# Three edits to a hybrid encoder layer: two reordered steps in the trunk, and two loads split by rows

**Profile.** One profiled execution on the slowest core, in us unless ns is written; L12 is line 12 of the kernel. 1 busy time (PEld: TensorE's weight loads), 2 busy tenths in 40 slices (PEclk: granted clock), 3 DMA queues, 4 the chain that ended last, 5 costly groups with the idle time before them and its releaser, 6 DMA issues.

```text
span 1374.0 us, 17210 instructions
## 1 busy us (share of the span) xinstructions
PE 1320.8 (96%) x7493; PEld 705.1 (51%) x7493; DVE 466.8 (34%) x930; ACT 242.1 (18%) x474; POOL 81.8 (6%) x63
## 2 busy tenths in 40 slices
PE   9989999999999999999999998999999999999896
PEld 5668967669866344343443443434344343434432
DVE  5544463244323333324222233221313322233233
ACT  4352232341112211011110110101011010101112
POOL 0063100034300000000000000000000000000001
PEclk9999999999999999999999999999999999999999
DMA  9433511103775999999999999999999999999994
GB/s 384 171 138 123 166 33 63 56 7 146 234 298 210 371 427 432 432 431 429 430 428 435 429 428 431 429 433 428 432 434 428 430 430 430 433 429 431 424 427 181
DMA packets 46510, 457.88 MB, mean 333 GB/s; under 512 B 12320, under 2 KB 20512, under 8 KB 28384
## 3 DMA queue, kind: packets, MB, share of 16 engines
q1 hardware_dynamic: 46144, 456.48, 79.9%
q10 hardware_dynamic: 288, 0.26, 0.1%
HBM read 452.09 MB, written 4.64 MB: 332 GB/s over the span
## 4 chain that ended last, share of the span: by engine, by line
PE 70%; DMA 25%; DVE 3%; ACT 1%; issue 1%; ACTq 0%; DVEq 0%
PE ps L1298 31%; DMA sb_slots<-in_w_up_dram 17%; PE ps L800 9%; DMA sb_slots<-in_w_down_dram 8%; PE ps L668 4%; PE ps L1269 4%; PE ps L909 4%; PE ps L926 3%; PE ps L1178 3%; PE ps L641 3%; PE ps L1337 2%; DVE sb_h L2431 1%; PE ps L1042 1%; PE ps L1360 1%; DVE sb_xg L2360 1%
## 5 line engine op out<-in xcount | busy, mean ns | idle before, releaser
L1298 PE MATMUL ps<-sb_slots,sb_xg 128*64 128x512 f32 x2044 | 460.3, 603 | 20.1 <-DMA sb_slots<-in_w_up_dram 15.2
L1298 PEld LDWEIGHTS ps<-sb_slots,sb_xg 128*64 128x64 f32 x2044 | 142.7, 138 | 290.9 <-issue 261.1
L1298 PE MATMUL ps<-sb_slots,sb_hidT 128*64 128x512 f32 x992 | 219.3, 594 | 4.7 <-DMA sb_slots<-in_w_down_dram 4.7
L1298 PEld LDWEIGHTS ps<-sb_slots,sb_hidT 128*64 128x64 f32 x992 | 72.5, 137 | 138.2 <-issue 137.1
L2393 DVE TENSOR_TENSOR sb_hg<-ps,sb_biases 128x512 f32<-128x512 f32 x32 | 22.1, 691 | 289.5 <-PE ps L641 289.5
L2431 DVE TENSOR_TENSOR sb_h<-sb_h,ps 128x512 f32<-128x512 f32 x90 | 56.5, 683 | 104.4 <-PE ps L1337 104.3
L1269 PEld LDWEIGHTS ps<-sb_onehot,sb_xn 128*128 128x128 f32 x720 | 81.5, 192 | 12.2 <-issue 12.2
L1269 PE MATMUL ps<-sb_onehot,sb_xn 128*128 128x128 f32 x720 | 84.4, 277 | 0.0
L1803 ACT ACTIVATE sb_g_sb<-ps 128x512 f32<-128x512 f32 x32 | 19.2, 599 | 323.3 <-PE ps L1298 323.3
L2623 POOL TENSOR_TENSOR sb_outb<-sb_h,sb_fw 128x512 f32<-128x512 f32 x3 | 3.8, 1284 | 998.2 <-DVE sb_h L2508 998.2
L1812 ACT ACTIVATE sb_y_hi<-ps,sb_small 128x512 fp32r<-128x512 f32 x31 | 21.3, 688 | 216.1 <-PE ps L1298 216.1
(11 more groups left out here) (387 smaller groups left out, 1398.8 us busy)
## 6 DMA issues: line engine op xcount, KB each, us to landing
sb_slots<-in_w_down_dram SPq DMA_DIRECT2D x26, 4096.0 KB, 31.4
sb_slots<-in_w_gate_dram SPq DMA_DIRECT2D x25, 4096.0 KB, 35.0
sb_slots<-in_w_up_dram SPq DMA_DIRECT2D x17, 4096.0 KB, 34.2
sb_slots<-in_w_up_dram SPq DMA_DIRECT2D x29, 2048.0 KB, 30.3
sb_slots<-in_w_gate_dram SPq DMA_DIRECT2D x13, 2048.0 KB, 15.7
sb_ring<-in_w_cols_dram SPq DMA_DIRECT2D x11, 2048.0 KB, 8.3
sb_slots<-in_w_down_dram SPq DMA_DIRECT2D x9, 2048.0 KB, 34.8
sb_slots<-in_w_down_dram SPq DMA_DIRECT2D x6, 1024.0 KB, 19.6
```

The lines of the kernel that those rows point to most:

```text
L1298: last = mm(o, x(k), columns(kind if kind != "up1" or k >= 4 else "up", w, i, j), start=(k == 0), stop=(k == KT8 - 1))
```

**Old kernel.**

- time, median of 3: 1376.81 us (1376.28 to 1377.53)
- profiled execution: 1375.87 us, span 1374.0 us
- TensorE busy: 1320.8 us, 96% of the span
- VectorE, ScalarE, GpSimd busy: 466.8, 242.1, 81.8 us
- granted TensorE clock, 76 to 96 us / 96 to 160 us: 0.92 / 0.97
- transfer engines' busy share, 330 to 1180 us / 1180 to 1340 us: 0.95 / 1.00
- TensorE busy in the same two stretches: 825.41 of 850 us / 150.94 of 160 us

**Reference program.**

```python
# trunk: h = x + w_o( sum_i sigmoid(gate_i(xn)) * (branch_i(xn) @ w_br[rows_i]) ),  xn = RMSNorm(x)
proj = xn @ p['w_in']                       # all branch inputs and gates
...
def memory_kv(mem, mem_norm_w, w_mem_kv):   # the two memory blocks of 128 rows
    kv = rmsnorm(mem, mem_norm_w) @ w_mem_kv
    ...
def mem_attend(q, mk, mv):                  # scores, probabilities, values
    s = jnp.einsum('bthd,bmhd->bhtm', q.astype(jnp.float32), mk.astype(jnp.float32)) * (MEM_HEAD_DIM ** -0.5)
    p = jax.nn.softmax(s, axis=-1)
    return jnp.einsum('bhtm,bmhd->bthd', p, mv.astype(jnp.float32)).astype(q.dtype)
...
# experts: every expert's w_gate, w_up, w_down is 1024 x 1024 f32
((ul + 1.0) * (gl * jax.nn.sigmoid(SWIGLU_ALPHA * gl))) @ w_down[e] + b_down[e]
...
y = rmsnorm(h, final_norm_w)
```

**Patch.** ScalarE evacuates the second memory block before the Exp, Ln and Sigmoid of the decay gates instead of after them. VectorE scales the first tile's probabilities between the second and the third quarter of pair 1 instead of after both. The final weights, and tiles 0 and 1 of the first half of the last down matrix, are loaded as one transfer of 119 rows and one of 9 rows each; tiles 2 and 3 of that half become one transfer of their own. Counts of the waits follow.

```diff
+        SKEWED = (PIECES - 2,)
+        LOW_ROWS = 119
+
         def parts(q):
+            if q in SKEWED:
+                return 5
             return 2 if q in (6, 7, 9, 10) else int(signals(q))
...
+            def skewed_half(kind, expert, k, q):
+
+                for t in range(2):
+                    for rows in (slice(0, LOW_ROWS), slice(LOW_ROWS, P)):
+                        dma(slot(q)[rows, 1024 * t:1024 * t + 1024], weights[kind][expert, rows, 4 * k + t, :]).then_inc(piece_in[q % SLOTS], 16)
+                tiles_in(kind, expert, k, q, 2, 4)
...
                 if n == 24:
                     sp_.wait_ge(S["accrd"], 6 * max(BIAS_ROUND))
-                    dma(fw[:, :], A["final_norm_w"].partition_broadcast(P)).then_inc(S["rout_in"], 16)
+                    dma(fw[0:LOW_ROWS, :], A["final_norm_w"].partition_broadcast(LOW_ROWS)).then_inc(S["rout_in"], 16)
+                    dma(fw[LOW_ROWS:P, :], A["final_norm_w"].partition_broadcast(P - LOW_ROWS)).then_inc(S["rout_in"], 16)
...
             q = order("down", E - 1)
             sp_.wait_ge(S["used"], q + 1 - SLOTS)
-            half("down", E - 1, 0, q)
+            skewed_half("down", E - 1, 0, q)
...
             f(small[:, 108:112], hb[:, 0:4], ACT.Exp)
+            evacuate(PJ_MEM[1])
             act.wait_ge(S["ab"], 1)
             f(small[:, 128:140], small[:, 112:124], ACT.Exp, scale=-1.0).then_inc(S["abx"], 1)
             act.wait_ge(S["ab"], 2)
             f(small[:, 128:140], small[:, 128:140], ACT.Ln).then_inc(S["abx"], 1)
             f(small[:, 144:156], small[:, 88:100], ACT.Sigmoid).then_inc(S["abx"], 1)
-            evacuate(PJ_MEM[1])
...
             scores_max(0)
-            other_quarters(1, hT)
+            second_quarter(1, hT)
             scores_scaled(0)
+            third_quarter(1, hT)
             link(v.memset(qm[:, :], 0.0))
```

More of the change, by code:

```diff
@@ L348, in build @@
         PIECES = 6 * E
+        SKEWED = (PIECES - 2,)
+        LOW_ROWS = 119
         def parts(q):
+            if q in SKEWED:
+                return 5
             return 2 if q in (6, 7, 9, 10) else int(signals(q))
+        assert not any(is_whole(q) for q in SKEWED)
         LANDED = [16 * sum(parts(p) for p in range(q % SLOTS, q + 1, SLOTS)) for q in range(PIECES)]
@@ L2049, in fourth_quarter, with second_quarter, third_quarter, other_quarters @@
                 v.tensor_tensor(dst[:, 1, HT:TOK], z3, u3, ALU.add).then_inc(S["ue"], 1)
-            def other_quarters(p, dst):
-                z2, z3 = (bank(b)[:, 0:HT] for b in pair_banks(p)[1:])
-                s1, u2 = part[:, 0, :], part[:, 1, :]
+            def second_quarter(p, dst):
+                z3, u2 = bank(pair_banks(p)[2])[:, 0:HT], part[:, 1, :]
                 dve.wait_ge(S["zp"], 7 * p + 6)
                 v.tensor_tensor(dst[:, 0, HT:TOK], z3, u2, ALU.add).then_inc(S["ue"], 1)
+            def third_quarter(p, dst):
+                z2, s1 = bank(pair_banks(p)[1])[:, 0:HT], part[:, 0, :]
                 dve.wait_ge(S["zp"], 7 * p + 7)
                 v.tensor_tensor(dst[:, 1, 0:HT], z2, s1, ALU.add).then_inc(S["ue"], 1)
+            def other_quarters(p, dst):
+                second_quarter(p, dst)
+                third_quarter(p, dst)
             second_sum(0)
@@ L2518, in _ @@
             last_y_low(0)
-            dve.wait_ge(S["rout_in"], 48)
+            dve.wait_ge(S["rout_in"], 64)
             last_add(0, 0)
@@ L2618, in _ @@
                 sums(s4, a12, s2, ALU.subtract).then_inc(S["ws"], 1)
-            pool.wait_ge(S["rout_in"], 48)
+            pool.wait_ge(S["rout_in"], 64)
             for a in range(TILES):
```

**Outcome.** The edit cost 0.69% of the run time.

The changed kernel takes 1385.59 us (median; 1383.23 to 1387.85) against 1376.55 us of the kernel before measured beside it: ratio 1.0069, 95% interval 1.0055 to 1.0084. It is 9 us slower, where 5.9 us less were forecast.

A forecast was written before the change was run, and what follows sets the result against it. TensorE was taken as the engine everything waits for at the first two of three places; 3.7 + 1.0 + 0.9 + 0.3 = 5.9 us off gave 1371.0 us, range 1368.6 to 1374.4.

The forecast's parts named there:

- The trunk terms: In the trunk, after the projections and in the first attention tile: 3.7, 1.0 and 0.9 us off.
- the evacuation ahead of the small operations: After the projections: evacuating the second memory block earlier removes TensorE's whole idle of 3.66 us, counted as 3.7.
- the clock: From 76 to 96 us, granted clock 0.92: without TensorE's idle, an estimated another 1 us comes back.
- the earlier probabilities: First attention tile: TensorE waits 1.25 us for scaled probabilities; scaling them before the third quarter takes 0.9 us off.
- the lead would reach the end: The trunk releases the expert weights' slots, so TensorE's and the transfers' later work should shift with it.
- the term for the row split: At the last down matrix's 1.35 us wait: same bytes in smaller parts, 0.3 us gained, between 1.3 gained and 2 lost.
- The rival of the forecast: Expert stage: waits for weights swallow the shift, uneven parts land late on top; 1377.5 us, no separate chance given.

**Why the prediction was wrong.**

**Main cause.** The loads by 119 and 9 rows cost more than the reordered steps gain. With the two steps alone the kernel took 1367.53 us (ratio 0.9949 to the kernel before); with the splits on top 1385.59 us (1.0069). The difference of the ratios, 0.0120, is 16.5 us. With the final weights' split alone it took 1372.61 us (0.9982), with the split half alone 1378.96 us (1.0020), so some 4.5 and 10 us are theirs; the 2 us that are left lie within the intervals of the ratios.

**The trunk terms were right in kind and small in size.** The forecast took 3.7 us off for the evacuation ahead of the small operations, 1.0 for the clock and 0.9 for the earlier probabilities, 5.6 in all. TensorE's first branch product came 3.87 us earlier, the products behind it won 1.60 more (the granted clock of 76 to 96 us rose from 0.92 to 1.00), and the probabilities were turned 1.42 us earlier still: 6.89 us. That the lead would reach the end was also right: with the loads whole it was 6.90 us at 1097 us and 8.26 at the last matrix, and the time fell by 8.1 us by the medians, 7.0 by the ratio. So even without the splits the time, 1367.53 us, lies below the range of the forecast (1368.6 to 1374.4): these terms were 1.3 us too small together, and the last wait was 0.32 us instead of 1.35.

**The step that failed** is the term for the row split: "the same bytes move in smaller parts", counted as 0.3 us gained and at most 2 lost, and only at the last wait. The final weights, split in the same way in the middle of a stage whose transfer engines are busy all the time, got no term at all. What failed was pricing a split by its bytes: against at most 2 us lost, the two splits cost 16.5. Nor is it the number of parts: cut by columns into just as many, the kernel took 1368.27 us; cut by rows into 112 and 16, 1377.16; into 120 and 8, 1378.35; into 119 and 9, 1385.59. Parts of all 128 rows cost nothing here, and all three cuts into fewer rows did cost.

**What a cut by rows does, first part: packets get slow.** The busy share of the transfer engines stayed at 1.0 while they moved 358 instead of 428 GB/s in the 24 us in which the final weights land (376 with 112 and 16 rows, 424 with columns). From the last load issued ahead of their landing to the next one, the lead over the kernel before fell by 5.63 us with 119 and 9 rows, 6.15 with the weights alone split so, 6.30 with 112 and 16 and 6.90 with 120 and 8, against 1.40 with the loads whole and 0.01 with columns (one execution each). The packet records of the traces show it directly; here the final weights' packets and, from 1100 to 1160 us, around their landing, the 32 KB packets of the expert weights, which no part of the change touches:

```
                          final weights' packets        32 KB packets
                          size   median   9 in 10 under  9 in 10 under
before, 128 rows          4 KB   159 ns   167 ns        1224 ns
119 and 9 rows            4 KB   254 ns   321 ns        1522 ns
119 and 9, weights only   4 KB   260 ns   323 ns        1766 ns
112 and 16 rows           4 KB   265 ns   306 ns        1413 ns
120 and 8 rows            4 KB   268 ns   310 ns        1632 ns
columns, 128 rows         2 KB    84 ns    92 ns        1224 ns
```

In cuts by rows the packets took 1.6 to 1.7 times as long, and others beside them were slowed, so engines hinder one another. As 119, 112 or 120 of the 128 packets belong to the part that starts at row 0, the slow medians cannot come from the few rows behind it alone. Where the engines meet is not shown by any run: it may be at the memory that is written or at the one that is read. The Trainium skill (SBUF — State Buffer, section on Door 1, the DMA port swizzle) has a rule that could explain it: the 128 partitions are reached through 16 ports, 8 partitions each, and not in blocks of 8 neighbours. By that rule, engines that share out 112 or 120 rows in another way than 128 could meet at ports; this is a guess that the packet times do not contradict, for neither the ports nor the rows that an engine writes are in a trace here.

**Second part: few engines carry the rows. What that costs is argued, not shown.** The number of packets under 512 bytes tells how many engines took part, for it rises by one for each engine of each added transfer: with the split half alone and 119 and 9 rows by 32 (12352 against 12320), with the final weights' split alone by none, with 112 and 16 rows in both by 80, with 120 and 8 by 53. For one pair that is 16, 32 and 23 in place of the 16 of a whole transfer, which fits 7 + 9, 16 + 16 and 15 + 8. The Trainium skill (DMA: Bandwidth & Descriptors, section on why a DMA increments its semaphore by 16) states that rule: the largest number up to 16 that divides the row count, and from the lowest engine on; the counts agree with the numbers, and which engines they are is not in the trace. 119 rows then lie with 17 rows on each of 7 engines, where 128 rows give 8. The packet records bear this out. On a busy engine each packet starts within 15 ns of the end of the one before; strung together so, the runs of the final weights' packets that can be told apart, each closed by a 4-byte packet, are mostly of 8 in the kernel before, of 17 with 119 and 9 rows (single ones are the other part's), of 7 with 112 and 16, of 8 with 120 and 8.

This fits the last wait, 6.67 us (5.33 with the half alone), against 2.98 and 2.96 us with 112 and 16 or 120 and 8 rows, and a ratio of 1.0069 against 1.0018 and 1.0015, about 7 us. But with the waits for the second-last down matrix added the gap is smaller, 7.86 us (8.56 with the half alone) against 5.24 and 6.28, in one execution each; and at the final weights, above, the uneven share cost no more than the even ones. No run had uneven engines with fast packets, so how much of the 7 us is due to the few engines stays open.

**The rival of the forecast** had the trunk's lead swallowed where the expert stage waits for weights, with the parts landing late on top, at 1377.5 us. The first half is refuted by the run with the loads whole (1367.53 us); the second half is what happened, and larger.

**What to carry to other kernels.**

Before a load is cut by rows, do not price it by its bytes alone: keep all 128 rows and cut by columns, which cost nothing here. This matters most in a stage whose transfer engines have no slack. A small load in a full stream is no small matter: 0.5 MB with 119 and 9 rows cost 4 to 5 us of the whole kernel. And a step of a sum that no row prices needs a range as wide as what hangs on it, or a forecast that leaves room for it.

**What the runs showed of the hardware that was not expected.**

- A busy share of 1.0 is not the full rate: with rows under 128 the transfer engines were busy all the time and moved 354 to 376 GB/s instead of 428 in the 24 us in which the final weights land.
- A slow transfer slows others: the 32 KB packets of other weights, 9 in 10 of which took under 1224 ns, went up to 1766 ns (9 in 10 under it) beside it.
- A wait at the end costs more than itself. Behind the wait of 6.67 us the granted clock was 0.50 (1.2 of 2.4 GHz) from 1360 to 1364 us, and the same matmuls took 8.10 us instead of 5.37. In all four kernels with the half cut by rows the clock fell during the last wait (2.96 to 6.67 us) and these matmuls took 6.68 to 8.10 us; in the other four, with waits of 0.32 to 1.46 us, they took 5.37.
